# Moving the last drain of the merging projection and the feed-forward norm behind the second weight split, with transposes three pairs ahead

## What was changed

The last drain of `w_out`, with the squares of its `x` on ScalarE, is taken out of the end of that product and put behind the split of the second half (half 1) of `w_ff1`'s first chunk, and the norm comes directly behind it (it stood behind half 3). ScalarE runs one square root on a single column after the split of half 0. In that chunk the two macs stand behind the third and the fourth load, no longer behind the first and the third; the queue loads them in that order too. The scale of the modulation is made between the variance and the reciprocal. TensorE turns three pairs before the first half, then each pair three ahead, where it was two; all of `xs`'s token half on VectorE is scaled before the first pair is split.

```diff
-        def mac_after(nk, macs):
+        def mac_after(nk, macs, at_end=False):
             nl = -(-nk // 4)
-            return {0: (), 1: (0,), 2: (0, nl // 2)}[macs]
+            return (nl - 2, nl - 1) if at_end else {0: (), 1: (0,), 2: (0, nl // 2)}[macs]
...
 @@ ScalarE
+            def norm_under(tag, squares, made, piece):
+                def after(j):
+                    if j == 0:
+                        nc.scalar.activation(sc[0][:, 0:1], ident[:, 0:1], ACT.Sqrt)
+                    elif j == 1:
+                        squares()
+                        norm(tag)
+                        act.wait_ge(S("mod_made"), made)
+                        piece(0)
+                        piece(1)
+                    else:
+                        piece(j)
+                        if j == 2:
+                            scaled(tag, range(2, 4))
+                return after
...
             weights(4, KD, lambda c: None, late=squares_of_x1, uniform=0, macs=2,
-                    first=split)
+                    first=split, leave_last=True)
...
-                weights(8, KD, relu_drain, late=f_hi_out, macs=0 if part else 2, leave_last=True, first=first_chunk(
-                    lambda: (act.wait_ge(S("mod_made"), 3), norm("ff")),
-                    modulated("ff", use, gmod[:, KD:2 * KD], modT[:, 3 * KD:4 * KD]),
-                    lambda: scaled("ff", range(2, 4))) if part == 0 else None)
+                weights(8, KD, relu_drain, late=f_hi_out, macs=0 if part else 2, leave_last=True, macs_at_end=part == 0,
+                        first=norm_under("ff", lambda: squares_of_x1(At(3)), 3,
+                                         modulated("ff", use, gmod[:, KD:2 * KD], modT[:, 3 * KD:4 * KD]))
+                        if part == 0 else None)
...
 @@ VectorE
-            def norm(tag):
+            def norm(tag, between=None):
                 dve.wait_ge(S(tag + "_sumsq"), 4)
                 token_sums(stat[:, 0:2], 0)
                 V.tensor_scalar(stat[:, 2:4], stat[:, 0:2], 1.0 / D, EPS, ALU.mult, ALU.add).then_inc(S(tag + "_var"), 1)
+                if between:
+                    between()
                 dve.wait_ge(S(tag + "_std"), 1)
...
+            def norm_under(tag, drain, scale, piece):
+                def after(j):
+                    if j == 1:
+                        drain()
+                        norm(tag, scale)
+                        scaled(tag, range(2, 4))
+                        piece(0)
+                        piece(1)
+                    elif j > 1:
+                        piece(j)
+                return after
...
-            weights(4, KD, add_gated(KD, S("x1_ready"), gate_m), macs=2, first=split)
-            mod_column(4, use)
+            x1_drain = add_gated(KD, S("x1_ready"), gate_m)
+            weights(4, KD, x1_drain, macs=2, first=split, leave_last=True)
+            scale_use = use
             use += 1
-            norm_scale(1, 4 * KD, vecB[:, 0:KD])
+            def last_x1():
+                x1_drain(At(3))
+                mod_column(4, scale_use)
...
 @@ TensorE
+            def modulated_ahead(tag, first_use):
+                def turn(p):
+                    for t in range(NT):
+                        pe.wait_ge(S(tag + f"_xs{t}"), p // 2 + 1)
+                    TR(pe, At(first_use + p), grid(xs, 2 * p * P))
+                def before(j):
+                    if j == 0:
+                        for p in range(3):
+                            turn(p)
+                    pe.wait_ge(S(tag + "_ready"), j + 1)
+                def after(j):
+                    if j + 3 < KD // 2:
+                        turn(j + 3)
+                return before, after
```

More of the change, by code:

```diff
@@ L403, in half_places, with load_of, act_halves @@
                     raw[:, L.slot(RING), 2 * j:2 * j + k, 0:width])
-        def mac_after(nk, macs):
+        def mac_after(nk, macs, at_end=False):
             nl = -(-nk // 4)
-            return {0: (), 1: (0,), 2: (0, nl // 2)}[macs]
-        def load_of(nk, macs, j):
-            return j // 2 + sum(1 for q in mac_after(nk, macs) if q < j // 2)
-        def act_halves(act, nk, width, h, L, after=None, macs=0):
+            return (nl - 2, nl - 1) if at_end else {0: (), 1: (0,), 2: (0, nl // 2)}[macs]
+        def load_of(j, where):
+            return j // 2 + sum(1 for q in where if q < j // 2)
+        def act_halves(act, nk, width, h, L, after=None, where=()):
             for j in range(-(-nk // 2)):
-                Lj = L + load_of(nk, macs, j)
+                Lj = L + load_of(j, where)
                 hi, lo, src = half_places(h + j, Lj, j % 2, min(2, nk - 2 * j), width)
@@ L420, in act_halves, with dve_halves @@
                     after(j)
-        def dve_halves(dve, nk, width, h, L, after=None, macs=0, mac=None):
+        def dve_halves(dve, nk, width, h, L, after=None, where=(), mac=None):
             nh = -(-nk // 2)
             for j in range(nh):
-                Lj = L + load_of(nk, macs, j)
+                Lj = L + load_of(j, where)
                 hi, lo, src = half_places(h + j, Lj, j % 2, min(2, nk - 2 * j), width)
                 split_lo(dve, h + j, lo, src, hi)
-                if (j % 2 == 1 or j == nh - 1) and j // 2 in mac_after(nk, macs):
-                    mac(mac_after(nk, macs).index(j // 2), Lj + 1)
+                if (j % 2 == 1 or j == nh - 1) and j // 2 in where:
+                    mac(where.index(j // 2), Lj + 1)
                 if after:
@@ L496, in ada_loads, with weights @@
                     macs_so_far += 1
-            def weights(w, chunks, nk, row0=0, col0=0, uniform=None, widths={}, macs=0):
+            def weights(w, chunks, nk, row0=0, col0=0, uniform=None, widths={}, macs=0, macs_at_end=False):
                 nonlocal macs_so_far
                 nh, nl = -(-nk // 2), -(-nk // 4) + macs
-                where = mac_after(nk, macs)
                 def chunk(c):
+                    where = mac_after(nk, macs, macs_at_end and c.known() and c.k == 0)
                     def between(q, L):
@@ L536, in _ @@
             for part in range(2):
-                weights(A["w_ff1"][0], 8, KD, col0=part * HALF1, macs=0 if part else 2)
+                weights(A["w_ff1"][0], 8, KD, col0=part * HALF1, macs=0 if part else 2, macs_at_end=part == 0)
                 weights(A["w_ff2"][0], 4, HALF1 // P, row0=part * HALF1)
@@ L759, in weights @@
             def weights(chunks, nk, drain, uniform=None, widths={}, first=None, late=None, macs=0, leave_last=False,
-                        during={}):
+                        during={}, macs_at_end=False):
                 nh, nl = -(-nk // 2), -(-nk // 4) + macs
@@ L776, in chunk @@
                     act_halves(act, nk, widths.get(c.k, CW) if c.known() else CW, c.times(nh, n.half),
-                               c.times(nl, n.load), after, macs)
+                               c.times(nl, n.load), after,
+                               mac_after(nk, macs, macs_at_end and c.known() and c.k == 0))
                 chunk_loop(act, chunks, chunks if uniform is None else uniform, chunk)
@@ L1590, in chunk @@
                     dve_halves(dve, nk, widths.get(c.k, CW) if c.known() else CW, c.times(nh, n.half),
-                               c.times(nl, n.load), after, macs, lambda o, L: mac(c.times(macs, macs_so_far) + o, L))
+                               c.times(nl, n.load), after,
+                               mac_after(nk, macs, macs_at_end and c.known() and c.k == 0),
+                               lambda o, L: mac(c.times(macs, macs_so_far) + o, L))
                 chunk_loop(dve, chunks, chunks if uniform is None else uniform, chunk)
@@ L1850, in _ @@
                 ff_use, ff_acc = use + 8 * (part == 0), n.acc
-                during_ff1 = (first_chunk(lambda: norm("ff"), modulated("ff", use), lambda: scaled("ff", range(2, 4))) if part == 0 else
-                              lambda j: x_drain(At(3)) if j == 1 else None)
-                weights(8, KD, square_drain, late=f_lo_out, macs=0 if part else 2, leave_last=True, first=during_ff1)
+                during_ff1 = (norm_under("ff", last_x1, lambda: norm_scale(1, 4 * KD, vecB[:, 0:KD]), modulated("ff", use))
+                              if part == 0 else lambda j: x_drain(At(3)) if j == 1 else None)
+                weights(8, KD, square_drain, late=f_lo_out, macs=0 if part else 2, leave_last=True, first=during_ff1,
+                        macs_at_end=part == 0)
                 use = ff_use + 16
@@ L2662, in _ @@
                 ff_use = use + 8 if part == 0 else use
-                weights(8, KD, h_hi, h_lo, late=turn_relu, first=modulated("ff", use) if part == 0 else (None, None))
+                weights(8, KD, h_hi, h_lo, late=turn_relu, first=modulated_ahead("ff", use) if part == 0 else (None, None))
                 use = ff_use + 16
```

## The computation

```python
def rmsnorm(x, g):
    y = x32 * lax.rsqrt(jnp.mean(x32 * x32, axis=-1, keepdims=True) + NORM_EPS)
    return (y * g.astype(jnp.float32)).astype(x.dtype)

def modulate(h, shift, scale):
    return h * (1.0 + scale[:, None, :]) + shift[:, None, :]

def first_block(...):
    silu_c = jax.nn.silu(c)
    mod = silu_c @ w_ada[l] + b_ada[l]
    shift_m, scale_m, gate_m, shift_f, scale_f, gate_f = jnp.split(mod, N_MOD, axis=-1)
    ...
    mix = jnp.concatenate([o_diff, o_mla], axis=-1) @ w_out[l]     # (256, 2048) @ (2048, 2048)
    x = x + gate_m[:, None, :] * mix
    h = modulate(rmsnorm(x, g_norm_ffn[l]), shift_f, scale_f)
    f = jnp.square(jax.nn.relu(h @ w_ff1[l])) @ w_ff2[l]           # w_ff1 (2048, 8192)
    x = x + gate_f[:, None, :] * f
```

## Baseline

| what | us |
|---|---|
| median of 3 runs | 2770.86 |
| lowest and highest run | 2767.34, 2771.53 |
| the profiled execution, its own time | 2769.39 |
| its span in the trace | 2767.7 |
| TensorE (PE) busy | 2603.1 (94%) |
| VectorE (DVE) busy | 1650.3 (60%) |
| ScalarE (ACT) busy | 1202.9 (43%) |

### One profiled run, no edit

How to read it: one execution, slowest core, us unless ns; L and a number is a source line. 1 busy time by engine, 2 the same in 40 slices (tenths; PEclk the granted TensorE clock), 3 DMA queues, 4 the chain that set the end, 5 groups by cost and what they waited for, 6 DMA issues and landing times.

```text
span 2767.7 us, 30697 instructions
## 1 busy us (share of the span) xinstructions
PE 2603.1 (94%) x11981; PEld 2157.9 (78%) x11981; DVE 1650.3 (60%) x1805; ACT 1202.9 (43%) x1579; POOL 10.8 (0%) x62
## 2 busy tenths in 40 slices
PE   1699578899999999999999999999999999999999
PEld 1588466678888888888888888888888888888887
DVE  7777878667645555555565685555555555445554
ACT  1344434444443344444444565454454443344443
POOL 0000000000000000000000000000000000000000
PEclk9999789999999999999999999999999999999999
DMA  9888357657755555555655485345555555555554
GB/s 400 298 296 284 123 210 269 250 197 277 266 184 197 185 187 190 198 183 184 197 182 167 155 257 166 126 139 195 176 191 184 195 182 198 192 188 194 184 194 141
DMA packets 254815, 566.07 MB, mean 205 GB/s; under 512 B 9968, under 2 KB 25069, under 8 KB 242157
## 3 DMA queue, kind: packets, MB, share of 16 engines
q1 hardware_dynamic: 252164, 562.87, 59.9%
q10 hardware_dynamic: 2538, 1.65, 0.2%
HBM read 562.39 MB, written 2.10 MB: 204 GB/s over the span
## 4 chain that ended last, share of the span: by engine, by line
PE 91%; DVE 6%; DMA 2%; issue 1%; ACT 1%; ACTq 0%; DVEq 0%
PE acc L440 84%; DVE acc_ada L1448 3%; PE tp L464 3%; DMA w_raw<-in_w_ada_dram 1%; PE sc L2798 1%; DVE w_lo L399 0%; PE sc L2890 0%; PE sc L2891 0%; DVE mxs L1730 0%; PE sc L2907 0%; PE sc L2466 0%; ACT w_hi L394 0%; DMA rowsA<-in_g_norm_mix_dram 0%; DVE pd L1721 0%; PE tp L2611 0%
## 5 line engine op out<-in xcount | busy, mean ns | idle before, releaser
L399 DVE TENSOR_TENSOR w_lo<-w_raw,w_hi 128x1024 fp32r<-128x1024 f32 (+2 forms) x878 | 1052.5, 1217 | 599.1 <-ACT w_hi L394 592.0
L394 ACT ACTIVATE w_hi<-w_raw 128x1024 fp32r<-128x1024 f32 (+2 forms) x878 | 911.9, 1054 | 861.0 <-PE acc L440 826.1
L440 PE MATMUL acc<-w_hi,h_hi 128*128 128x512 f32 (+2 forms) x2272 | 710.8, 394 | 8.4 <-DVE h_lo L1542 5.4
L440 PE MATMUL acc<-w_lo,h_hi 128*128 128x512 f32 (+2 forms) x2272 | 700.4, 390 | 0.0
L440 PE MATMUL acc<-w_hi,h_lo 128*128 128x512 f32 (+2 forms) x2272 | 700.0, 389 | 0.0
L440 PEld LDWEIGHTS acc<-w_lo,h_hi 128*128 128x128 f32 x2272 | 428.1, 189 | 88.6
L440 PEld LDWEIGHTS acc<-w_hi,h_lo 128*128 128x128 f32 x2272 | 428.0, 189 | 88.4
L440 PEld LDWEIGHTS acc<-w_hi,h_hi 128*128 128x128 f32 x2272 | 419.3, 189 | 89.7 <-DVE h_lo L1542 6.3
L440 PE MATMUL acc<-w_hi,f_hi 128*128 128x512 f32 x864 | 268.7, 392 | 0.0
L440 PE MATMUL acc<-w_hi,f_lo 128*128 128x512 f32 x864 | 266.2, 389 | 0.0
L440 PE MATMUL acc<-w_lo,f_hi 128*128 128x512 f32 x864 | 266.1, 389 | 0.0
(11 more groups left out here) (431 smaller groups left out, 1705.1 us busy)
## 6 DMA issues: line engine op xcount, KB each, us to landing
w_raw<-in_w_ff_dram SPq DMA_DIRECT2D x128, 1024.0 KB, 5.3
w_raw<-in_w_in_dram SPq DMA_DIRECT2D x108, 1024.0 KB, 5.0
w_raw<-in_w_ada_dram SPq DMA_DIRECT2D x96, 1024.0 KB, 5.5
w_raw<-in_w_ffn_gate_dram SPq DMA_DIRECT2D x44, 1024.0 KB, 5.1
w_raw<-in_w_ffn_up_dram SPq DMA_DIRECT2D x44, 1024.0 KB, 5.1
w_raw<-in_w_ffn_down_dram SPq DMA_DIRECT2D x44, 1024.0 KB, 5.0
w_raw<-in_w_out_dram SPq DMA_DIRECT2D x32, 1024.0 KB, 5.0
w_raw<-in_w_up_fox_dram SPq DMA_DIRECT2D x8, 1024.0 KB, 5.0
```

The costliest lines, as they stand in the source:

```text
L394: nc.scalar.activation(dst, src, ACT.Copy).then_inc(hi_done, 1)
L399: nc.vector.tensor_tensor(dst, src, hi.bitcast(F32), ALU.subtract).then_inc(lo_done, 1)
L440: last = nc.tensor.matmul(acc[b][:, t, 0:width], st[:, kt, t * P:(t + 1) * P], w[:, slot, kt - 2 * j, 0:width], start=(kt == 0 and n == 0) ...
```

## On the chip

The edit hardly moved the run time (-0.41%).

Over six runs of each, the kernel before took 2771.2 us (2767.34 to 2772.89) and the changed kernel 2759.7 us (2756.17 to 2760.54). The ratio is 0.9959, with a 95% interval of 0.9946 to 0.9972, so the change gains 11.5 us, and by the interval between 8 and 15 us. The profiled execution of the changed kernel has a span of 2758.7 us, 9.0 us under that of before.

What follows compares the result with a forecast made beforehand. The prediction took TensorE to bound the kernel nearly everywhere except the seam before the first feed-forward product. Gains of 8.9 us at the first matmul and 3.3 us inside the chunk sum to 12.2 us: 2758.6 us, range 2755.0 to 2763.5.

Steps and rivals of the forecast that it cites:

- the sum would start 7.9 us sooner: Seam between projection and first feed-forward product: norm's sum starts at about 542.5 instead of 550.4 us, 7.9 us gained.
- the first matmul would come 8.9 us sooner: End of the seam: first feed-forward matmul at about 547.9 instead of 556.8 us, 8.9 us gained.
- The table load out of the chain: ScalarE in the seam: the 1.28 us table load moves to an idle stretch, 1.3 us gained.
- The third transposed pair: TensorE ahead of the first feed-forward matmul: turning a third pair there costs about 0.3 us.
- the waits inside the chunk would go: First feed-forward chunk: multiply-adds at its end and turning three ahead make pairs ready before their half, 3.3 us gained.
- 1.4 for the clock behind it: Behind the 1.9 us wait in the first chunk: clock averaging 0.71 over 5 us loses another 1.4 us.
- The sum was 12.2 us: Whole change: 8.9 us at the first matmul and 3.3 us inside the chunk, 12.2 us gained.
- the gain would reach the end nearly whole: Behind the first chunk: TensorE is the limit again, so the 12.2 us should reach the end nearly whole.
- The rival, that late loads would starve the second chunk: Second chunk: loads held by later multiply-adds stall TensorE repeatedly, ending near 2777 us; given little, slower overall 0.02.

## Afterwards

### Why the prediction was right, and where it was wrong

The main cause of the measured 11.5 us is the order of work on VectorE and ScalarE. The last drain of the projection stands behind two weight splits instead of ahead of them, so that these two are made while TensorE still multiplies, and the norm and the modulated pairs stand two splits earlier than before. This order gives a ratio of 0.9964 with the multiply-adds, the two pairs ahead and the table load as in the kernel before; the stretch from the end of the projection to the first relu drain then becomes 10.9 us shorter, of 14.2 with the whole change. With only the norm and the pairs put back, and all else of the change left in, the gain is gone within the noise (2770.39 us, ratio to the kernel before 0.9998, 0.9988 to 1.0007), and the stretch is 47.4 us, against 50.1 before and 35.9 with the change.

- That TensorE waited 11.4 us for the scaled rows because the norm's sum stood behind splits and a multiply-add, and that the sum would start 7.9 us sooner: right, it was 7.98 us. Of these, 4.5 were there with the norm still behind its four splits, from the drain behind two of them and the multiply-add moved; moving the norm gave the other 3.45.
- That the first matmul would come 8.9 us sooner: 9.27 us. Two small terms in it were off. The table load out of the chain was put at 1.3 us; with the early square root left out alone the first matmul came 0.92 us later and the stretch was only 0.6 us longer. The third transposed pair was to cost 0.3 us; with two pairs ahead the first matmul came no sooner (9.52 against 9.42 us behind the projection), as TensorE waits for its split rows meanwhile.
- That the waits inside the chunk would go, with the half clock behind them: they went, but for another reason, and this is the step that failed. The prediction gave it to the multiply-adds at the end of the chunk and the turning three ahead. That its term was saved although its reason was wrong is luck: the norm, moved for the earlier start, took the waits away too. The diff itself shows the flaw: one multiply-add stands behind the sixth split both before and after. What changed is the pair behind it. Before, it was the fourth pair, which TensorE needed at once; now it is the sixth, which TensorE needs two halves later. With the multiply-adds put back alone the stretch was 36.1 us against 35.9, with no wait inside the chunk. Moved alone in the kernel before, they made a second wait (1.94 and 2.08 us) and the stretch longer, 51.3 against 50.1. With the norm and pairs late, neither the moved multiply-adds nor three pairs ahead helped: waits of 1.92 and 2.08 us.
- The size of that term, 3.3 us, was too small; it was 4.93. It had the wait of 1.9 us and 1.4 for the clock behind it. The 1.4 was read from 570 to 575 us, which begins 1.1 us before the wait ends; the six microseconds behind the wait, at 0.72, lose 1.7. So 1.9 and 1.7 went. Another 0.5 is a shorter half-clock stretch behind the first matmul, and the remaining 0.8 is one transposed pair fewer among the matmuls (0.36) and smaller gaps. What the prediction had no term for is that two pairs ahead leave two short waits of their own: with the new order and all else of the change, but two pairs ahead, the stretch was 1.8 us longer.
- The sum was 12.2 us, and the stretch itself gained 14.2. The measured 11.5 us has an interval of 8 to 15 us, which holds both; that 12.2 lies nearer to 11.5 says nothing. In the two traces 9.0 us are left of the 14.2, as the clock differed between the two executions in stages that the change does not touch; the largest part is around 1700 us, 0.77 against 0.89 for 30 us.
- That the gain would reach the end nearly whole: right. From the first relu drain to the end of the span it is 2179.5 to 2179.7 us in four traces with a clock of 0.89 around 1700 us, the kernel before among them and two kernels with an early norm; 2181.2 us in two with 0.83; and 2182.8 to 2182.9 us in two with 0.77, the changed kernel among them. The clock of that stage orders all eight, and the change takes nothing back behind the stretch.
- The rival, that late loads would starve the second chunk, did not come: in the changed kernel no wait of TensorE from 500 to 592 us is left but 2.2 and 0.4 us ahead of the first matmul, and behind 592 us its waits are those of the kernel before (1.2 us for split weights, 0.2 and 0.2).

### What to carry to other kernels

On engines that run in order, ask of each long side task not where it stands by number but which piece of the critical work stands behind it, and when its consumer needs that piece. The same 2.35 us multiply-add behind the same split cost TensorE about 3.6 us ahead of a pair that was due, and no wait ahead of one that TensorE needed two halves later.

The same pattern is still there in the changed kernel: in the first norm of the block, which the change does not touch, the multiply-add behind the sixth split stands ahead of the fourth pair, and TensorE waits for that pair, 2.00 us in the trace before and 1.94 in that of the changed kernel. The wait alone is 2 us, and with the clock behind it, as in the second norm, 3.6; this is an estimate of what is left there, and no run here tried it.

To measure a gain of a few microseconds in a long kernel, take a stretch between two fixed events in the trace. Whole runs of the kernel before varied between 2767 and 2776 us. The stretch shows a change of 14.2 us clearly and not one of a few tenths, as the half clock behind its first matmul varied by 1.4 us between nearly equal kernels.

### What the runs showed of the hardware

Behind a wait of TensorE of about 2 us the half clock mostly came, and it came when the matmuls had begun again. In every one of the five waits of 1.92 to 2.08 us inside this chunk (one in the kernel before, two with the norm late, two with the multiply-adds alone moved) one of the first three groups of matmuls behind the wait took 1.03 to 1.22 us for two instead of 0.62 to 0.73, and the half clock stayed for some groups. None of the waits of 0.33 and 0.43 us did this. In the kernel before that made 3.6 us of a wait of 1.9. But it is not certain: the same kind of wait stands once in the first norm of all eight kernels, 1.93 to 2.09 us long, and seven were followed by half clock and one, the longest, was not. These are its matmul and its stretch, from the run with the norm late:

```profile
117.33 0.73 PE L440 MATMUL acc<-w_hi,h_hi 128*128 128x512 f32 x2 [2.09 <-DVE h_lo L1582]
```

```profile
117.00:122.00 5.00, 4.67 (x22) 3.88 (x23) 2.96 (x5) 1.61 (x3) 0.00 (x0) 1.00 0.77 298
```

Nor does the half clock need a wait. Around 1700 us TensorE does not wait at all, and the clock falls to 0.50 while it runs the short matmuls of the attention scores, each pair of them taking 0.37 us and then 0.59: 5.7 us behind the first of them in the kernel before and 2.8 us in the changed one. With the earlier fall the half clock lasts longer there: 30 us at 0.77 instead of 0.89 lose 3.6 us more, and the two traces differ by 3.3 us behind the first relu drain.

The rows of the table load show that a switch of ScalarE's functions can cost less than its own duration, 0.92 us at the first matmul for a load of 1.28 us, when the engine has nothing to do meanwhile but wait for VectorE.
